# A gated recurrence: one weighing per level, two state updates per step, and the 16-row mask as scaled block copies

**Profiler page.** One profiled execution on the slowest core, in us unless ns is written; L12 is line 12 of the kernel. 1 busy time (PEld: TensorE's weight loads), 2 busy tenths in 40 slices (PEclk: granted clock), 3 DMA queues, 4 the chain that ended last, 5 costly groups with the idle time before them and its releaser, 6 DMA issues.

```text
span 1858.7 us, 28333 instructions
## 1 busy us (share of the span) xinstructions
PE 1728.2 (93%) x11006; PEld 1494.0 (80%) x11006; DVE 1269.5 (68%) x2251; ACT 832.7 (45%) x1639; POOL 84.2 (5%) x154
## 2 busy tenths in 40 slices
PE   4999897999999999999788999998899999989998
PEld 3778676798888888877577999775799887879996
DVE  1445877469886667578676887868677886665544
ACT  2524753242222232445645444357544446664442
POOL 1001052000000000001130000000000000000000
PEclk9899998999999999999789999999999999999999
DMA  9533022246556655243425998651689865316653
GB/s 297 188 114 89 21 80 69 69 136 186 172 175 204 181 178 174 80 138 97 136 92 154 283 275 263 221 140 42 175 254 275 265 235 167 91 55 184 185 171 132
DMA packets 338565, 299.41 MB, mean 161 GB/s; under 512 B 7984, under 2 KB 292384, under 8 KB 338304
## 3 DMA queue, kind: packets, MB, share of 16 engines
q1 hardware_dynamic: 337008, 293.44, 51.5%
q0 software_dynamic: 1424, 4.16, 0.9%
HBM read 296.52 MB, written 1.05 MB: 160 GB/s over the span
## 4 chain that ended last, share of the span: by engine, by line
PE 71%; DVE 10%; DMA 9%; ACT 5%; issue 4%; SPq 1%; DVEq 0%; ACTq 0%
PE bank L1112 69%; DMA raw<-in_ffn_w_in 3%; PE bank L1126 2%; DVE ACC L2391 2%; DMA raw<-in_ffn_w_out 2%; ACT whigh L1783 2%; DVE wlow L2375 1%; DMA AWH<-in_w_ada 1%; DMA raw<-in_w_down 1%; DVE A L2829 1%; DMA raw<-in_w_up 1%; DMA raw<-in_w_in 1%; ACT A L2062 1%; SPq L925 0%; DVE nmax L2802 0%
## 5 line engine op out<-in xcount | busy, mean ns | idle before, releaser
L2375 DVE TENSOR_TENSOR wlow<-raw,whigh 128x2048 fp32r<-128x2048 f32 (+2 forms) x183 | 409.7, 2243 | 230.7 <-ACT whigh L1783 230.4
L1783 ACT ACTIVATE whigh<-raw 128x2048 fp32r<-128x2048 f32 (+2 forms) x183 | 343.3, 1879 | 340.7 <-PE bank L1112 104.7
L1112 PE MATMUL bank<-HTH,whigh 128*128 128x256 f32 (+1 forms) x1440 | 445.3, 309 | 7.8 <-issue 5.4
L1112 PE MATMUL bank<-HTH,wlow 128*128 128x256 f32 (+1 forms) x1440 | 441.4, 307 | 0.0
L1112 PE MATMUL bank<-HTL,whigh 128*128 128x256 f32 (+1 forms) x1440 | 441.4, 307 | 0.0
L1112 PEld LDWEIGHTS bank<-HTH,whigh 128*128 128x128 f32 x1440 | 274.8, 191 | 20.8 <-issue 5.9
L1112 PEld LDWEIGHTS bank<-HTH,wlow 128*128 128x128 f32 x1440 | 274.8, 191 | 12.6
L1112 PEld LDWEIGHTS bank<-HTL,whigh 128*128 128x128 f32 x1440 | 274.9, 191 | 11.7
L2391 DVE SCALAR_TENSOR_TENSOR ACC<-A,cond,ACC 128x256 f32<-128x256 f32 x546 | 257.3, 484 | 16.5
L1112 PE MATMUL bank<-whigh,HTH 128*128 128x512 f32 (+1 forms) x560 | 216.0, 386 | 16.0 <-DVE HTL L2699 6.1
L1112 PE MATMUL bank<-wlow,HTH 128*128 128x512 f32 (+1 forms) x560 | 210.6, 376 | 0.0
(11 more groups left out here) (246 smaller groups left out, 2187.6 us busy)
## 6 DMA issues: line engine op xcount, KB each, us to landing
raw<-in_ffn_w_in SPq DMA_DIRECT2D x88, 512.0 KB, 5.5
A<-in_ada_w SPq DMA_DIRECT2D x38, 1024.0 KB, 7.1
A<-in_w_ada SPq DMA_DIRECT2D x28, 1024.0 KB, 5.4
raw<-in_w_gate SPq DMA_DIRECT2D x44, 512.0 KB, 5.2
raw<-in_w_up SPq DMA_DIRECT2D x44, 512.0 KB, 6.4
raw<-in_ffn_w_out SPq DMA_DIRECT2D x20, 1024.0 KB, 5.7
raw<-in_w_down SPq DMA_DIRECT2D x18, 1024.0 KB, 6.7
raw<-in_w_in SPq DMA_DIRECT2D x14, 1024.0 KB, 7.0
```

The lines of the kernel that those rows point to most:

```text
L1112: return nc.tensor.matmul(out, lhsT, rhs, start=start, stop=stop, skip_group_check=True)
L1783: nc.scalar.activation(parts(loads[n])[0], raw_slot(loads[n]), ACT.Copy).then_inc(*made("split_high", loads[n]))
L2375: V.tensor_tensor(low, raw_slot(loads[n]), as_float(high), ALU.subtract).then_inc(*made("split_low", loads[n]))
```

**Old kernel.**

| what | value |
|---|---|
| median of 3 runs | 1862.81 us |
| lowest, highest | 1857.42, 1864.36 us |
| profiled execution, its own time | 1860.45 us |
| its span in the profile | 1858.7 us |
| mean granted TensorE clock | 0.972 |
| busy TensorE / VectorE / ScalarE / GpSimd | 1728.2 / 1269.5 / 832.7 / 84.2 us |

**Reference program.**

```python
def hgrn_scan(k, v, log_f, s0, q=None):
    # S_t = diag(f_t) S_{t-1} + k_t v_t^T,   o_t = S_t^T q_t
    def step(s, inp):
        cum = jnp.cumsum(lf, axis=2)
        last = cum[:, :, -1:, :]
        s_new = jnp.exp(last[:, :, 0, :])[..., None] * s + \
            jnp.einsum('bhsd,bhse->bhde', kc * jnp.exp(last - cum), vc)
        o_inter = jnp.einsum('bhtd,bhde->bhte', qc * jnp.exp(cum), s)
        diff = cum[:, :, :, None, :] - cum[:, :, None, :, :]
        decay = jnp.exp(jnp.where(mask, diff, -jnp.inf))      # mask: s <= t
        att = jnp.einsum('bhtd,bhsd,bhtsd->bhts', qc, kc, decay)
        return s_new, o_inter + jnp.einsum('bhts,bhse->bhte', att, vc)
    ...
for d, (off, rev) in enumerate(((OFF_FF, False), (OFF_FB, True))):
    kx, lfx = hg_gate(hg_heads(col(ux, off, HG_W)), lb_dirs[d])
    ...
    oc, s_ctx = hgrn_scan(fl(kc), fl(vc), fl(lfc), s0, fl(qc) if ctx_out else None)
    ox, _ = hgrn_scan(fl(kx), fl(vx), fl(lfx), s_ctx, fl(qx))
    o_x = o_x + fl(ox)
```

**Patch.**

- `W` and `HW` are laid out level by level, and queries and keys lie in one address space, so that one VectorE operation with a stride between the two sources weighs both halves of a level (7 operations a step in place of 14). The transposed keys go where the gate columns of the same tile were, or into the old second key buffer.
- `STEP` is cleared once a recurrence; the state's product is made head by head (four products of 64x64 in place of two of 128x128), so that the rest stays zero, and VectorE updates the state in two operations on all 128 partitions in place of four on 64.
- The mask of level 4 (blocks of 16) leaves VectorE: ScalarE copies four blocks of 32 partitions, scaled by a column that is 1 on the rows of the keys and 0 on the others (`rows16`).

```diff
+        A12 = place("A12", a1, [P, NF * 512 + 11264])
...
+        rows16 = sb("rows16", [P, 2])
...
-        HW = [ap.rearrange("p (k j c) -> p k j c", k=2, j=8) for ap in (cut(0, 2048), HW2[:, :])]
-        W = cut(2048, 1792).rearrange("p (k j c) -> p k j c", k=2, j=LEVELS)
+        HW = [ap.rearrange("p (j k c) -> p k j c", k=2, j=8) for ap in (cut(0, 2048), HW2[:, :])]
+        HWJ = [ap.rearrange("p (j k) -> p j k", j=8) for ap in (cut(0, 2048), HW2[:, :])]
+        W = cut(2048, 1792).rearrange("p (j k c) -> p k j c", k=2, j=LEVELS)
+        WJ = cut(2048, 1792).rearrange("p (j k) -> p j k", j=LEVELS)
...
-        KT2 = [cut(a, 256).rearrange("p (k c) -> p k c", k=2) for a in (5376, 11008)]
+        KT2_AT = 11008
...
+        def kt2_at(l, t, d):
+            if d:
+                return NF * 512 + KT2_AT
+            return 2304 * t + (OFF_K if first_way(l, t) == 0 else OFF_Z)
...
+        def both_halves(l, t, d, j):
+            w = 1 << j
+            at = [(kt2_at(l, t, d), qt2_at(l, t))[(i == later(d))] + w * i for i in range(2)]
+            whole = A12[:, 0:1]
+            return bass.AP(whole.tensor, whole.offset + at[0],
+                           [list(whole.ap[0]), [2 * w, 128 // w], [at[1] - at[0], 2], [1, w]])
...
-        MASK_ORDER = (4, 0, 1, 2, 3)
+        MASK_ORDER = (0, 1, 2, 3)
...  (block_copies)
+            for b in range(4):
+                queries = 32 * b + 16 * later(d)
+                out.append((4, slice(32 * b, 32 * b + 32), slice(queries, queries + 16), slice(16 * b, 16 * b + 16)))
...  (copy_blocks, ScalarE)
+                    act.wait_ge(*upto("rows_set"))
-                        last = nc.scalar.activation(AS[keys, d, :, queries], PAIRS[1][keys, :, j % 4, at], ACT.Copy)
+                        last = nc.scalar.activation(AS[keys, d, :, queries], PAIRS[1][keys, :, j % 4, at], ACT.Copy,
+                                                    scale=rows16[keys, d:d + 1] if j == 4 else 1.0)
...  (state product, TensorE)
-                            last = mm(STEP[:, P * p:P * p + P], KS[:, P * p:P * p + P], U[:, t, OFF_I + P * p:OFF_I + P * p + P], True, True)
+                            for hh in range(2):
+                                c = P * p + DH * hh
+                                last = mm(STEP[DH * hh:DH * hh + DH, c:c + DH], KS[:, c:c + DH], U[:, t, OFF_I + c:OFF_I + c + DH], True, True)
...  (recurrence, VectorE)
+                dve.wait_ge(*upto("attended", l, out_groups(l) - 1))
+                V.memset(STEP, 0.0)
...  (weigh)
-                        w, e = halves_of(W[:, :, j, :], j), halves_of(hw[:, :, j, :], j)
-                        for i, src in ((later(d), qt2(l, t)), (1 - later(d), KT2[s % 2])):
-                            last = V.tensor_tensor(w[:, :, :, i, :], e[:, :, :, i, :], halves_of(src, j)[:, :, :, i, :], ALU.mult)
-                        last.then_inc(*made("weighed", l, s, j))
+                        w, e = (ap[:, j, :].rearrange("p (b i w) -> p b i w", i=2, w=1 << j) for ap in (WJ, HWJ[s % 2]))
+                        V.tensor_tensor(w, e, both_halves(l, t, d, j), ALU.mult).then_inc(*made("weighed", l, s, j))
...  (step)
-                        for hh in range(2):
-                            r = slice(DH * hh, DH * hh + DH)
-                            was, to = (ST[(s // 2 + i) % 2][r, d, p, DH * hh:DH * hh + DH] for i in range(2))
-                            last = V.scalar_tensor_tensor(out=to, in0=was, scalar=TOT[r, s % 2, p:p + 1],
-                                                          in1=STEP[r, P * p + DH * hh:P * p + DH * hh + DH],
-                                                          op0=ALU.mult, op1=ALU.add)
+                        was, to = (ST[(s // 2 + i) % 2][:, d, p, :] for i in range(2))
+                        last = V.scalar_tensor_tensor(out=to, in0=was, scalar=TOT[:, s % 2, p:p + 1],
+                                                      in1=STEP[:, P * p:P * p + P], op0=ALU.mult, op1=ALU.add)
...
+            V.tensor_reduce(rows16[:, :], ident[:, :].rearrange("p (g i r) -> p i g r", g=4, i=2), AX.XY, ALU.add) \
+                .then_inc(*made("rows_set"))
```

More of the change, by code:

```diff
@@ L637, in scanned_sum, with first_way, qt2_at, kt2 @@
             return U[:, t, OFF_K:OFF_K + 256]
+        def first_way(l, t):
+            return next(d for s, t2, d, out in scan_steps(l) if t2 == t and out)
+        def qt2_at(l, t):
+            return 2304 * t + OFF_Z + 256 * first_way(l, t)
         def qt2(l, t):
-            a = OFF_Z + 256 * next(d for s, t2, d, out in scan_steps(l) if t2 == t and out)
-            return U[:, t, a:a + 256].rearrange("p (k c) -> p k c", k=2)
+            a = qt2_at(l, t)
+            return A12[:, a:a + 256].rearrange("p (k c) -> p k c", k=2)
+        def kt2_at(l, t, d):
+            if d:
+                return NF * 512 + KT2_AT
+            return 2304 * t + (OFF_K if first_way(l, t) == 0 else OFF_Z)
+        def kt2(l, t, d):
+            a = kt2_at(l, t, d)
+            return A12[:, a:a + 256].rearrange("p (k c) -> p k c", k=2)
+        def both_halves(l, t, d, j):
[4 more added lines that the diff above has]
+                           [list(whole.ap[0]), [2 * w, 128 // w], [at[1] - at[0], 2], [1, w]])
         banks = ctx.enter_context(nc.psum_tensor("bank", [P, NBANKS + 2, 512], F32))
@@ L696, in block_copies @@
                     out.append((j, slice(keys, keys + w), slice(queries, queries + w), slice(w * b, w * b + w)))
+            for b in range(4):
+                queries = 32 * b + 16 * later(d)
+                out.append((4, slice(32 * b, 32 * b + 32), slice(queries, queries + 16), slice(16 * b, 16 * b + 16)))
             return out
         def need_masked(eng, l, s, j):
-            eng.wait_ge(*upto("masked", l, s, 4 if j == ROUND_END[1] else MASK_ORDER[-1]))
+            if j == ROUND_END[0]:
+                eng.wait_ge(*upto("masked", l, s, MASK_ORDER[-1]))
             eng.wait_ge(*upto("blocks_copied", l, s))
@@ L2158, in take_decays @@
                             act.wait_ge(*upto("query_decays", l, s - 2))
-                        nc.scalar.activation(KT2[s % 2], ps[:, 0:256].rearrange("p (k c) -> p k c", k=2), ACT.Copy) \
+                        nc.scalar.activation(kt2(l, t, d), ps[:, 0:256].rearrange("p (k c) -> p k c", k=2), ACT.Copy) \
                             .then_inc(*made("drained_act", "kt2", l, s))
@@ L2938, in weigh @@
                         dve.wait_ge(*upto("read_out", l, s - 2))
-                    hw = HW[s % 2]
                     for j in LEVEL_ORDER:
-                        w, e = halves_of(W[:, :, j, :], j), halves_of(hw[:, :, j, :], j)
-                        for i, src in ((later(d), qt2(l, t)), (1 - later(d), KT2[s % 2])):
-                            last = V.tensor_tensor(w[:, :, :, i, :], e[:, :, :, i, :], halves_of(src, j)[:, :, :, i, :], ALU.mult)
-                        last.then_inc(*made("weighed", l, s, j))
+                        w, e = (ap[:, j, :].rearrange("p (b i w) -> p b i w", i=2, w=1 << j) for ap in (WJ, HWJ[s % 2]))
+                        V.tensor_tensor(w, e, both_halves(l, t, d, j), ALU.mult).then_inc(*made("weighed", l, s, j))
                 def mask(n):
```

**Outcome.**

| | kernel before | changed kernel |
|---|---|---|
| median | 1862.07 us (20 runs) | 1865.56 us (20 runs) |
| lowest, highest | 1854.41, 1868.94 us | 1858.80, 1874.07 us |
| profiled execution: span, mean granted TensorE clock | 1858.7 us, 0.972 | 1861.8 us, 0.968 |
| busy TensorE / VectorE / ScalarE | 1728.2 / 1269.5 / 832.7 us | 1731.0 / 1252.3 / 848.5 us |

VectorE has 17 us less to do, ScalarE 16 us more.

The account below looks back on a forecast made before the run. TensorE was taken to pace the two recurrences, with VectorE hardly in the chain. Terms of +0.8, plus about 1, minus 1 to 3 us summed to near nothing: 1861.5 us, range 1854 to 1868.

Parts of the forecast that it names:

- no change that matters: Whole kernel: time within 0.5% of the kernel before, chance 0.88; faster by over 0.5% 0.07, slower 0.05.
- four added copies, 0.2 us each, fit into a gap of 0.94 us: Recurrence steps: ScalarE's four block copies hold the masks back some 0.8 us, which a gap of about 0.94 us takes up.
- two more state products cost TensorE 0 to 0.2 us a step: Recurrence steps: two more state products on half the columns, in pairs, add 0 to 2.4 us over twelve steps.
- the ends: Ends of the recurrences, where no other work covers VectorE: about 0.5 us given back at each.
- The sum's own terms: Both recurrences: +0.8 us, plus about 1 (state products), minus 1 to 3 (ends); taken as near nothing.
- VectorE doesn't pace the steps: In the recurrences TensorE sets the pace; VectorE is nearly as busy, but the chain hardly passes through it.
- the rival of 1847 us: Recurrences: VectorE paces; about 1.3 us less in each of twelve steps gives 1847 us; faster by over 0.5% had 0.07.

**Why the prediction was wrong.**

The forecast was no change that matters, with a middle 1.3 us below the kernel before; the time stayed in the range, but the change is slower, by 0.24% (0.13 to 0.36). Its three parts were also run apart: the weighing part (seven operations of VectorE in place of fourteen), the state part (four half-width state products on TensorE, two state operations on VectorE) and the mask part (the mask of 16 rows as four scaled copies on ScalarE).

**Main cause: the mask of 16 rows on ScalarE.** Put alone into the kernel before, it makes the time 1.0023 (1.0003 to 1.0043) of that kernel's, as much as the whole change (1.0024). The state part alone gives 1.0001 (0.9988 to 1.0013), the weighing part alone 0.9985 (0.9970 to 0.9999). Taking the mask part out of the changed kernel leaves 1.0009 (0.9990 to 1.0027), lower than the whole change but with overlapping intervals, so its size within the change is not settled. What the mask part does is plain in the trace: VectorE's four other masks may not start before ScalarE has written its blocks, since the scaled copies also put zeros where those masks then write. Near the end of layer 0 the level products are done at 305.24 us, the copies at 305.59, and the masks start at 305.62. With idle products in TensorE's waits, which held its clock at full through the steps, this part makes the last three steps of layer 0 0.28, 0.36 and 0.33 us longer and the last two of layer 1 0.66 (some 0.2 of it perhaps from the idle products) and 0.25 us.

**Step that failed: "four added copies, 0.2 us each, fit into a gap of 0.94 us".** The gap was read rightly: VectorE's mask operation lay in time that it waited anyway. The copies were mis-sized. Four took 1.26 us, not 0.8: one copy of 32 partitions by 64 with a column of scales takes 306 ns, while the kernel's own unscaled copy of 32 by 128 takes 264. An estimate from its unscaled copies (264 ns for 128 elements a partition, 379 ns for 256 on 64 partitions, so 0.9 ns an element) gives about 207 ns for 64 elements without the column: the 0.2 us fits such a copy, and about 0.1 us for the column of scales was left out. No run took the column away, so this division is not shown. The Trainium skill has such a term (ScalarE: Activation LUTs, section What ACT_TABLE_LOAD costs): a fixed part of 186 ns, 0.833 ns an element, and some 93 ns more for each operand that is a column. The trace agrees with the difference: from 264 ns less 53 ns for 64 elements fewer (by the Trainium skill's 0.833 ns), to 306 ns, is 95 ns. The totals that the Trainium skill gives by estimate, 293 and 332 ns, are 26 to 29 ns above what was measured. With 306 ns in place of 0.2 us the sum would have overrun the gap by 0.3 us, which is what the wait shows (1.68 us of TensorE before it reads the masks instead of 1.36).

**Step that failed, the other way: "two more state products cost TensorE 0 to 0.2 us a step".** They save. Four products on 64 columns of the array take 0.45 us a step (2.7 us over six) where two on 128 columns took 0.72 (4.3 over six), and the middle steps of layer 0 repeat every 10.01 us instead of 10.27. The Trainium skill has the mechanism (TensorEngine Tiling (Array Packing), sections Available Configurations and Key Properties): tiles of the array load weights and multiply in parallel, and two of 128 by 64 fit side by side. The trace agrees with it: records of two such products start 0.007 us apart.

**Term without a gain: the ends.** The sum took off about 0.5 us at each end of the recurrences, 1 to 3 us in all, because no other work covers VectorE there. No run shows that gain: with the weighing part alone the last two steps of layer 0 repeat every 8.90 and 7.69 us, as before, and it is at the ends that the mask part makes the steps longer. The sum's own terms gave between -1.2 and +0.8 us, so the forecast lay at their lower edge.

**Step that was missing: TensorE's clock at the ends.** The sum held no term for it. In the profile of the change TensorE waits 1.68 us before the last reading of layer 0, the granted clock falls to half there, and the last level products take 6.24 us instead of 3.60; from 1.18 us ahead, the kernel goes to 3.1 us behind within that step. But these waits are not shown to be what separates the two kernels, as I had thought when I read the trace first. Filling them with idle products kept the clock up and gained more for the kernel before (0.9932 of its time, 0.9912 to 0.9952) than for the changed one (from 1.0024 to 0.9991, 0.9971 to 1.0012). And without the mask part the wait was 1.35 us and the clock fell behind it, where 1.36 us had left it alone in the profile of the kernel before; with the weighing part alone TensorE's work and its 1.36 us were the same, and the clock fell too (5.73 us for the last level products). The Trainium skill explains how both can be (TensorE: Matmul & The Clock Gate, section Part 1: The HAM clock gate): what watches TensorE runs free and doesn't start with the kernel, so equal waits meet it at different moments. One profile of each kernel, with the clock once up and once down in the last step, then shows a difference that is partly luck.

**Where the gain of the state part went.** Its steps are shorter by 0.25 us, but alone it took as long as the kernel before, and its mean granted clock over the timed runs was 0.965, against 0.969 of the kernel before beside it; the changed kernel, whose state products are the same, had 0.965 too, while the mask part alone (0.969) and the weighing part alone (0.970) stayed where the kernel before was. So with the state part the clock is down for longer. That this alone eats the gain is not shown: with idle products in the waits its clock came back to 0.974, and it was still at 0.9966 of the kernel before, above the 0.9932 which the kernel before reached with them.

**What held.** VectorE doesn't pace the steps. Weighing in seven operations leaves every step period within 0.01 us (9.73, 10.27, 11.17 us), as forecast, and the rival of 1847 us, that 1.3 us less of VectorE a step would come off the time, is out.

**What stays open.** The full-clock periods give the mask part 1.7 to 1.9 us, and timed alone it costs about 4 us (0.23%). The rest may be clock at other moments, or start and end of the stretches; the runs don't divide it. Nor do they say why idle products gain the kernel before 0.7% and the changed kernel 0.3% only. With them, the full-clock steps of the two kernels add up to the same (98.2 us changed, 98.3 before), so that difference of 0.6% is not in the steps: in one profile of each, 6.6 us of it lie ahead of the first level products of the recurrences and behind the start of the last.

**What to carry to other kernels.**

A gap on one engine is filled from another only if the filling is sized by the engine's own nearest rows, with its operands: here a copy with a column of scales took 306 ns where an unscaled one twice as large took 264. A mask that others must wait for shouldn't go to the engine whose copies already end just before them. And where a kernel's ends hold short dependent steps, take the granted clock of several executions before you put a difference down to a wait: a single profile can have it on either side.

**What the runs showed of the hardware.**

Products on half the array's columns, in pairs: eight records of 64 columns took 0.45 us a step where four of 128 took 0.72. Idle products of the identity, 1.6 to 2.3 us of them in a wait, went with a full granted clock through the last level products in all four filled kernels and both layers (3.34 to 3.71 us, where those that ran at a lowered clock took 5.4 to 6.24). Round the end of layer 0's recurrence the clock stood at half for 17 to 27 us in the six profiles without them and for 10 to 17 us in the four with them. The kernel before took 0.7% less with them, of a 1.86 ms program, the largest effect of this study; how much of that comes from the three waits alone is not shown.
